# Softmax probabilities of a hybrid encoder block transposed by DMA, and the output bias added on GpSimd

## The edit

From the second group on the probabilities of both attentions are transposed by a DMA that SyncE issues, from SBUF to SBUF, in place of TensorE and ScalarE: one transfer per block of 128 queries, for attention 128 x 3072 (128 x 2048 at the ends of the sequence), for the memory attention 128 x 1024. The first group keeps the transposes on TensorE. The attention probabilities lie packed and have two buffers from the second group on, used in turn; the transposed ones keep one. The output bias is no longer a matmul of each output projection: it is spread over all partitions once, and GpSimd adds it to each loaded tile of x. The scheduler is given a cost of its own for the transposing transfers (on SyncE) and for the addition.

```diff
+    def trans_dma(out, in_, reads, writes, sem):
+        n = 1
+        for s_ in in_.shape:
+            n *= s_
+        sc.op("sp", lambda: nc.sync.dma_start_transpose(out, in_), reads=reads, writes=writes, dma=sem, nbytes=0, cost=2.0 if n < 4 * 128 * 512 else 0.4 + n * 2.3e-5)
...
-    dma("pool", bout_pad[0:1, :], b_out_d.unsqueeze(0), [], [cb2], bosem)
+    dma("pool", bout_pad[:], b_out_d.partition_broadcast(P), [], [bo_b], bosem)
...
-    Pt = view(181, 6, BF16, (8, 384))
-    PTt = [view(187 + 2 * k, 2, BF16, (8, P)) for k in range(3)]
+    Pf = view(181, 6, BF16, (3072,))
+    PTf = view(187, 6, BF16, (24, P))
+    Pg, Pg_b = mk(98, 6, BF16, 3072)
+    tr_sem = [DmaSem(nc, "tr%d" % k) for k in range(3)]
...
+    NPE = 1
...
                 dma("sp", xs[t][0], x_d[b * P:(b + 1) * P, :], [], [xs[t][1]], xres_sem[g % 2][t])
+                sc.op("pool", lambda: nc.gpsimd.tensor_tensor(xs[t][0], xs[t][0], bout_pad[:], ALU.add), reads=[bo_b], writes=[xs[t][1]], cost=2.2)
...
+            nk = len(kbs)
+            par = t % 2 if g else 0
+            Pc, Pc_b = ((Pf, Pt_b), (Pg, Pg_b))[par]
+            Pt = Pc[:, 0:8 * nk * P].rearrange("p (h n) -> p h n", h=8)
...
+            def ptr():
+                if g < NPE:
+                    for u in range(nk):
+                        bk, bkb = bank_p()
+                        pst = bk[:].bitcast(BF16).rearrange("p (h n) -> p h n", h=8)
+                        sc.op("pe", tr_group([(pst[:, i, :], Pc[:, (8 * u + i) * P:(8 * u + i + 1) * P]) for i in range(8)]),
+                              reads=[Pc_b, id_b], writes=[bkb], cost=pe_cost(8, P))
+                        sc.op("act", lambda u=u, pst=pst: nc.scalar.copy(PTf[:, 8 * u:8 * u + 8, :], pst), reads=[bkb], writes=[PTt_b], cost=1.02)
+                        give_p(bk, bkb)
+                else:
+                    trans_dma(PTf[:, 0:8 * nk, :], Pc[:, 0:8 * nk * P], [Pc_b], [PTt_b], tr_sem[0])
+                flags["PTt"] = 1
+                flags[("Pt", par)] = 0
...
-                if bias:
-                    pairs = [(ones_pad[:], bout_pad[:, u * 512:(u + 1) * 512])] + pairs
-                    rd = rd + [cb2]
...
             def p_tr():
-                bk, bkb = bank_p()
...
+                if g < NPE:
...
+                else:
+                    trans_dma(pta, pa.rearrange("p h m -> p (h m)"), [pb], [ptb], tr_sem[1])
```

More of the change, by code:

```diff
@@ L82, in op @@
         if dma is not None:
-            o.cost = self.ISSUE[e]
+            o.cost = self.ISSUE[e] if cost is None else cost
             if dma.last is not None and not dma.group:
@@ L447, in build_program @@
     sc.op("dve", lambda: nc.vector.memset(ones_pad[0:1, :], 1.0), writes=[cb2])
-    sc.op("dve", lambda: nc.vector.memset(bout_pad[:], 0.0), writes=[cb2])
+    bo_b = Buf()
     sc.op("dve", lambda: nc.vector.memset(bpad, 0.0), writes=[bpad_b])
@@ L899, in build_program @@
     qT_sem = DmaSem(nc, "qT")
-    Pt = view(181, 6, BF16, (8, 384))
-    PTt = [view(187 + 2 * k, 2, BF16, (8, P)) for k in range(3)]
+    Pf = view(181, 6, BF16, (3072,))
+    PTf = view(187, 6, BF16, (24, P))
+    Pg, Pg_b = mk(98, 6, BF16, 3072)
+    tr_sem = [DmaSem(nc, "tr%d" % k) for k in range(3)]
     p_atoms = [fresh(181 + 0.5 * k, 0.5).atoms[0] for k in range(24)]
     Pt_b = Buf(p_atoms[0:12])
-    PTt_b = [Buf(p_atoms[12 + 4 * k:16 + 4 * k]) for k in range(3)]
+    PTt_b = Buf(p_atoms[12:24])
     hTm = [(view(181 + 2 * k, 2, BF16, (KC, P)), Buf(p_atoms[4 * k:4 * k + 4])) for k in range(2)]
@@ L1071, in f @@
                     b_ = st["b"]
-                    flags["Pt"] = 1
+                    flags[("Pt", par)] = 1
                     for h2 in range(2):
@@ L1076, in f @@
                         sc.op("act", lambda bk=bk, hh=hh: nc.scalar.activation(
-                            Pt[:, hh, w0:w1], bk[:, w0:w1], AF.Exp, bias=a[:, 1, hh:hh + 1], scale=0.125, accum_out=a[:, 2, hh:hh + 1]),
-                            reads=[bkb, b_[1]], writes=[Pt_b, b_[2]], cost=0.78)
+                            Pt[:, hh, :], bk[:, w0:w1], AF.Exp, bias=a[:, 1, hh:hh + 1], scale=0.125, accum_out=a[:, 2, hh:hh + 1]),
+                            reads=[bkb, b_[1]], writes=[Pc_b, b_[2]], cost=0.78)
                         give_p(bk, bkb)
@@ L1095, in den2 @@
                 for hh in range(8):
-                    sc.op("dve", lambda hh=hh: nc.vector.tensor_scalar(Pt[:, hh, w0:w1], Pt[:, hh, w0:w1], a[:, 4, hh:hh + 1], None, ALU.mult),
-                          reads=[b_[4]], writes=[Pt_b], cost=0.33)
+                    sc.op("dve", lambda hh=hh: nc.vector.tensor_scalar(Pt[:, hh, :], Pt[:, hh, :], a[:, 4, hh:hh + 1], None, ALU.mult),
+                          reads=[b_[4]], writes=[Pc_b], cost=0.33)
                 free_asm.append((a, b_))
-            def ptr(k):
-                def f():
-                    bk, bkb = bank_p()
[L1103 to L1111, removed]
+            def ptr():
[11 more added lines that the diff above has]
+                flags[("Pt", par)] = 0
             def pv():
@@ L1115, in pv @@
                 pairs = []
-                for k in kbs:
+                PT4 = PTf[:, 0:8 * nk, :].rearrange("p (j x) n -> p j x n", j=4)
+                for n_, k in enumerate(kbs):
                     for h2 in range(2):
-                        pairs.append((vz[:, t + k, 64 * h2:64 * h2 + P], PTt[k][:, 4 * h2:4 * h2 + 4, :]))
-                sc.op("pe", mm_group(bk[:].rearrange("p (j n) -> p j n", j=4), pairs), reads=[vz_b] + [PTt_b[k] for k in kbs], writes=[bkb], cost=pe_cost(len(pairs), 512))
+                        pairs.append((vz[:, t + k, 64 * h2:64 * h2 + P], PT4[:, :, h2 * nk + n_, :]))
+                sc.op("pe", mm_group(bk[:].rearrange("p (j n) -> p j n", j=4), pairs), reads=[vz_b, PTt_b], writes=[bkb], cost=pe_cost(len(pairs), 512))
                 st["pv"] = (bk, bkb)
@@ L1129, in pt_free @@
             def pt_free():
-                return not flags.get("Pt")
+                return not flags.get(("Pt", par))
             def ptt_free():
@@ L1144, in attention, with proj @@
             add(t0 + 8.0, den2)
-            for n_, k in enumerate(kbs):
-                add(t0 + 10.0 + 0.4 * n_, ptr(k), *([banks_free(1)] + ([ptt_free] if n_ == 0 else [])))
+            add(t0 + 10.0, ptr, ptt_free, *([banks_free(1)] if g < NPE else []))
             add(t0 + 12.6, pv, banks_free(1))
             add(t0 + 13.4, pv_ev)
-        def proj(t, weights, wbufs, lhs, lhsb, bias):
+        def proj(t, weights, wbufs, lhs, lhsb):
             out = []
@@ L1174, in a @@
             def a():
-                st["b"] = proj(t, WO, [WO_b], lambda k: ymixT[:, k, t * P:(t + 1) * P], ymc_b + [yma_b[t]], True)
+                st["b"] = proj(t, WO, [WO_b], lambda k: ymixT[:, k, t * P:(t + 1) * P], ymc_b + [yma_b[t]])
             def b():
@@ L1229, in s_mm @@
             def s_mm():
-                st["s"] = proj(t, WK, WK_b, lambda k: ha[:, k, :], [hb], False)
+                st["s"] = proj(t, WK, WK_b, lambda k: ha[:, k, :], [hb])
             def s_max():
@@ L1255, in p_tr @@
             def p_tr():
[L1256 to L1261, removed]
+                if g < NPE:
+                    bk, bkb = bank_p()
+                    pst = bk[:].bitcast(BF16).rearrange("p (k n) -> p k n", k=KC)
+                    sc.op("pe", tr_group([(pst[:, 2 * h + mt, :], pa[:, h, mt * P:(mt + 1) * P]) for h in range(4) for mt in range(2)]),
+                          reads=[pb, id_b], writes=[bkb], cost=pe_cost(8, P))
+                    sc.op("act", lambda: nc.scalar.copy(pta, pst), reads=[bkb], writes=[ptb], cost=1.02)
+                    give_p(bk, bkb)
+                else:
+                    trans_dma(pta, pa.rearrange("p h m -> p (h m)"), [pb], [ptb], tr_sem[1])
             def o_mm():
-                st["o"] = proj(t, VW, VW_b, lambda k: pta[:, k, :], [ptb], False)
+                st["o"] = proj(t, VW, VW_b, lambda k: pta[:, k, :], [ptb])
                 note("mc", g, t)
@@ L1272, in mem_chain @@
             add(t0 + 8.6, s_rec)
-            add(t0 + 10.0, p_tr, banks_free(1))
+            add(t0 + 10.0, p_tr, *([banks_free(1)] if g < NPE else []))
             add(t0 + 12.4, o_mm, banks_free(2), seen("vw"))
```

## What the kernel has to compute

```python
h = rms_norm(x, g_mix)
u = h @ w_in + b_in                       # 1024 -> 1792: GLU (1024), q (512), k (128), v (128)
y_conv = silu(layer_norm(depthwise_conv31(glu(u_glu))))          # 512 channels
# 8 query heads, 2 key/value heads of 64; 128-query blocks against 3 neighbouring 128-key blocks
s = where(mask, q @ k.T * 0.125, -inf)
m = maximum(max(s), sink)
p = exp(s - m); denom = sum(p) + exp(sink - m)
y_attn = (p / denom).astype(v.dtype) @ v
x = x + (concat(y_conv, y_attn) @ w_out + b_out)
# 4 memory heads of 256 against 256 memory tokens
x = x + softmax(rms_norm(x) @ w_q @ km.T / 16) @ vm @ w_o
x = x + (silu(rms_norm(x) @ w_gate) * (rms_norm(x) @ w_up)) @ w_down   # 2816 wide
out = rms_norm(x)
```

## Baseline

| | |
|---|---|
| median of 3 executions | 2043.26 us (2042.62 to 2226.06) |
| the profiled execution, its own time | 2022.34 us |
| its span in the profile (slowest core) | 2021.1 us; the eight cores 1992.3 to 2021.1 |
| mean granted TensorE clock of the cores | 0.959 to 0.968 |
| TensorE busy | 1837.6 us (91%) |
| VectorE busy | 1105.7 us (55%) |
| ScalarE busy | 867.0 us (43%) |
| GpSimd busy | 119.3 us (6%) |
| chain that ended last | 73% TensorE, 10% DMA, 6% VectorE, 6% issue |

### One profiled run, no edit

How to read it: one execution, slowest core, us unless ns; L and a number is a source line. 1 busy time by engine, 2 the same in 40 slices (tenths; PEclk the granted TensorE clock), 3 DMA queues, 4 the chain that set the end, 5 groups by cost and what they waited for, 6 DMA issues and landing times.

```text
span 2021.1 us, 34157 instructions; the slowest of 8 cores (1992.3 to 2021.1 us)
## 1 busy us (share of the span) xinstructions
PE 1837.6 (91%) x11318; PEld 968.6 (48%) x11516; DVE 1105.7 (55%) x2422; ACT 867.0 (43%) x1753; POOL 119.3 (6%) x206
## 2 busy tenths in 40 slices
PE   2979998975775999999999999999999999999997
PEld 2535556842332444554454445444544544554443
DVE  3646665755353546744764475367547644754432
ACT  3535543543532453544445344535444553545210
POOL 1100000001001000000100000000000000000000
PEclk8989998977987999999999999999999999999999
DMA  7989864678079416322622353153316223521532
GB/s 162 192 188 204 208 158 159 154 192 233 1 132 141 148 64 212 122 103 73 217 106 92 121 200 113 62 200 136 103 64 224 105 80 128 180 100 58 188 141 99
DMA packets 80933, 281.03 MB, mean 139 GB/s; under 512 B 7159, under 2 KB 38777, under 8 KB 62872
## 3 DMA queue, kind: packets, MB, share of 16 engines
q1 hardware_dynamic: 72440, 230.40, 34.9%
q0 software_dynamic: 3712, 31.66, 11.5%
q10 hardware_dynamic: 4608, 16.78, 2.1%
HBM read 273.16 MB, written 65.10 MB: 167 GB/s over the span
## 4 chain that ended last, share of the span: by engine, by line
PE 73%; DMA 10%; issue 6%; DVE 6%; ACT 3%; SPq 1%; POOL 0%; DVEq 0%; ACTq 0%; POOLq 0%
PE bank L365 48%; PE bank L1401 15%; PE bank L373 5%; DMA arena<-s_y 2%; PE bank L745 2%; ACT arena L386 1%; DMA arena<-x 1%; PE bank L1042 1%; DMA arena<-s_out 1%; DMA s_v<-arena 1%; DMA arena<-s_gu 1%; DMA arena<-w_dw 1%; DMA s_y<-arena 1%; PE bank L485 1%; DVE asm L1060 1%
## 5 line engine op out<-in xcount | busy, mean ns | idle before, releaser
L365 PE MATMUL bank<-arena 128*128 128x512 bf16 (+1 forms) x5581 | 1268.0, 375 | 44.4 <-DMA arena<-s_out 7.6
L365 PEld LDWEIGHTS bank<-arena 128*128 128x128 bf16 x5724 | 553.7, 99 | 628.5 <-issue 58.1
L1401 PE MATMUL bank<-arena 128*128 128x512 bf16 x1370 | 316.9, 379 | 2.1 <-DVE arena L1412 0.6
L386 ACT ACTIVATE arena<-arena 128x1024 bf16<-128x1024 f32 x130 | 137.2, 1055 | 310.4 <-DVE arena L1412 148.3
L1076 ACT ACTIVATE arena<-bank,asm 128x384 bf16<-128x384 f32 (+1 forms) x256 | 146.6, 573 | 162.8 <-DVE asm L1064 123.5
L1401 PEld LDWEIGHTS bank<-arena 128*128 128x128 bf16 x1408 | 133.7, 98 | 149.7 <-issue 7.5
L1367 ACT ACTIVATE arena<-bank 128x512 f32<-128x512 f32 x176 | 105.1, 597 | 214.1 <-PE bank L365 210.2
L373 PE MATMUL bank<-ident,arena 128*128 128x128 bf16 x2080 | 157.8, 224 | 34.2 <-DVE arena L603 13.7
L373 PEld LDWEIGHTS bank<-ident,arena 128*128 128x128 bf16 x2080 | 137.0, 100 | 80.2 <-issue 47.5
L1060 DVE TENSOR_REDUCE asm<-bank 128x1 f32<-128x384 f32 (+1 forms) x256 | 139.4, 545 | 58.2 <-PE bank L1046 50.0
L392 POOL TENSOR_TENSOR stat<-stat,mhalf 128x1 f32<-128x1 f32 x130 | 79.2, 610 | 1411.2 <-DVE stat L390 1340.5
(11 more groups left out here) (83 smaller groups left out, 1265.0 us busy)
## 6 DMA issues: line engine op xcount, KB each, us to landing
arena<-s_gu SPq DMA_DIRECT2D x88, 1024.0 KB, 5.7
arena<-x SPq DMA_DIRECT2D x64, 512.0 KB, 9.5
arena<-s_wd SPq DMA_DIRECT2D x32, 1024.0 KB, 4.9
out<-arena ACTq DMA_DIRECT2D x32, 512.0 KB, 6.0
arena<-s_wd SPq DMA_DIRECT2D x16, 768.0 KB, 4.2
s_gu<-w_gate_up POOLq DMA_DIRECT2D x11, 1024.0 KB, 11.1
s_mem<-w_memory POOLq DMA_DIRECT2D x8, 1024.0 KB, 13.6
arena<-s_mem SPq DMA_DIRECT2D x8, 1024.0 KB, 7.3
```

The source lines that it names most:

```text
L365: ins = nc.tensor.matmul(out_ap, l, r, start=(k == 0), stop=(k == n - 1))
L386: sc.op("act", lambda: nc.scalar.activation(junk, src, AF.Square, accum_out=st[:, 0:1]), reads=[srcb], writes=[junkb, stb], cost=1.26)
L1401: sc.op("pe", lambda t=t, bk=bk: nc.tensor.matmul(bk[:], actT[:, c, t * P:(t + 1) * P], w3[:, c - c0, :], start=(c == 0), stop=(c == NFC - ...
```

## Expected

TensorE was taken to bound the later groups; 10.85 us off each of seven groups (76 us) and about 2 us off the first turn 2043 into 1965. With about 1 us per group given back: 1972 us, range 1945 to 2050.

## Measured

The edit cost 0.75% of the run time.

The changed kernel took 2061.64 us in the median against 2044.33 us before, 20 executions of each; the ratio is 1.0075 (95% interval 1.0044 to 1.0107), so slower by a little under 1%. In some executions of either kernel the cores of one die show a lower granted clock and take longer; every ratio here compares the executions without it. The forecast was 1972 us. The profiled execution took 2069.59 us, its slowest core 2068.4 us, the others 2017.0 to 2054.8 us.

The account below looks back on a forecast made before the run.

Parts of the forecast that it names:

- Work taken from TensorE there should come off the time nearly one for one.: Later groups: TensorE is busy 175.75 of 180 us at full clock, so removed work shortens the time nearly equally.
- The saved work, 10.85 us a group: Per overlapped group: 128 transposes at 0.070 us save 9.0 us of TensorE, eight bias matmuls 1.85 us.
- fall on an engine that is nearly idle: Output bias: four GpSimd additions per group, on a nearly idle engine; no time was charged for them.
- The transfers, taken as two to three times 4.5 us: Transposing DMA: 768 KB takes 4.5 us at a weight load's rate, two to three times that for small elements.
- The 35.7% that I set beside 24 MB: DMA traffic per group: about 4 MB added beside 24 MB that took 35.7% of the DMA engines.
- my guess that the transfers themselves stay hidden: SyncE's queue: feed-forward matmuls hide most transfer delay behind four weight slots; only about 1 us per group given back.
- The rival in my prediction: TensorE waits for late transposes: 24 us exposed per group against 10.85 saved, about 2134 us; slower by over 2%, 0.16.
- the full saving: Each of the seven groups prepared beside another group's feed-forward, the first overlapped one included, saves 10.85 us.

## Looking back

### Why the prediction was wrong

The main cause of the measured outcome: the work did leave TensorE, but each group no longer ended with TensorE. Part P of the next group became the longer chain, and at every hand-over (where one group's feed-forward ends and the next begins) TensorE stood waiting for it and for VectorE: idle 10.3 us a group instead of 2.9, with the granted clock at 0.98 over the group instead of 1.00. Two things in the change were shown to cost time. GpSimd's additions of the bias hold VectorE up in the 30 us after the hand-over; cut to one column, with every engine's order kept, they give back 4.0 us a group, and the ratio falls from 1.0075 to 0.998. And the instruction order was laid for transposing transfers that take 11.4 us; laid for 7.5 us, without the additions, a group is 1.6 us shorter again and the ratio falls further to 0.9906 (on the slowest cores TensorE is idle 6.1 us a group in both, so this gain is in shorter busy time, at a clock of 0.99 instead of 0.98). Kernels with the one-column addition leave the bias out of the other columns, so they show what a part costs and are no kernels to use.

**"Work taken from TensorE there should come off the time nearly one for one."** This step failed. It was read from 175.75 us busy of 180, but a chain with 13 us of slack lay beside TensorE (the last norm of part P ended so much ahead of the feed-forward), and the change both shortened the feed-forward's side and lengthened that chain. Of the 8.9 us that could be had per group (worked out in the next paragraph), none came: 185.6 us before, 188.0 us after. Where they went: 185.6 less 8.9 is 176.7 us, and the 11.3 us above that are 7.4 us more idle time and 4.0 us more busy time than the remaining work should take (177.7 us instead of 182.7 - 8.9). A clock of 0.98 over 178 us accounts for about 3.6 us of the latter, an estimate.

**The saved work, 10.85 us a group.** Mis-sized by a fifth. I divided the busy time of the transposes, 13.5 us, by 192. In the stream eight transposes hold the next matmul back by 0.45 us (1124.54 to 1124.99 us in the kernel before), 0.056 us each, so 128 are 7.2 us; a bias matmul holds its place for 0.21 us, eight are 1.7 us.

**The GpSimd additions, said to "fall on an engine that is nearly idle".** This was the term that was missing: I put them at nothing. GpSimd was idle, but VectorE is not independent of it: a scaling of 0.30 us took up to 2.26 us beside an addition of 2.13 us. By the Trainium skill, "SBUF — State Buffer", section "SBUF: two separate sides", VectorE and GpSimd share a pair of ports that whichever starts first locks for its whole instruction, where VectorE runs in a two-port mode or has two SBUF inputs. The trace agrees, with 0.30 us against 2.26 us for the SBUF operation, a second one that ends at 998.05 us when the additions end at 997.94 us, and an unchanged 0.67 us for one that reads PSUM; which of the two conditions the scaling meets no row says. With all transposes kept on TensorE, so with nothing of the DMA in it, the additions alone took a group from 184.6 to 189.8 us.

**The transfers, taken as two to three times 4.5 us.** Alone they are faster than that: a lone transfer of 768 KB landed after 4.6 us, and the longest from 700 us on after 10.2 us. Cutting each to 128 x 128 with the order kept left the middle groups at 188.7 us (ratio 1.0099), so neither their length nor their traffic is what the change paid for there. (The 35.7% that I set beside 24 MB belongs to 21.66 MB; nothing hangs on it.) What counts is the place that the order gives to the matmul behind them. With the additions cut, an order laid for 11.4 us gave 2025.78 us, for 7.5 us 2010.36 us, for 4.6 us 2096.27 us. Too generous, part P grows and TensorE waits at the hand-over; too tight, TensorE waits for the transfer, 10.4 us a group. On the generous side my guess that the transfers themselves stay hidden was right: in the changed kernel TensorE waited 2.3 us in all for them from 700 us on. The rival in my prediction, TensorE waiting for late transposes, was this second side; the changed kernel sits on the first.

**The first overlapped group.** I gave it the full saving; it got 0.8 us. This group was not TensorE's to begin with: before the change TensorE was idle 31 of its 203 us. In the changed kernel its first transfer landed 32.5 us after its issue, beside weight conversions on the software queue that themselves took 18 to 28 us, and TensorE waited 20.0 us for it. That wait is not what held the group, though: with the transfers cut to 128 x 128 it was gone, TensorE waited 28.3 us for VectorE in its place, and the group ended at about the same time (781.2 us, and 782.5 us with whole transfers; the slowest core of each).

What stays open: of the 11.3 us a group by which the changed kernel missed the 176.7 us, the additions account for 4.0 and the order for 1.6; the other 5.7 no run explains. Even with the transfers cut to 128 x 128, an order laid for 4.6 us and no full additions a group takes 180.5 to 182.5 us. The rows show 1 to 3 us of waits for transfers, about 3 us for VectorE and a clock of 0.98 to 1.00 in it; no run separated these. That the idle time is what lowers the clock is a reading of their coming together in the same slices, not the result of a run.

### What to carry to other kernels

Before work is taken from an engine that is busy 98% of the time, look for the chain that ends next, at the places where one stage hands over to the other, and how much slack it has; here it was 13 us in a group of 185 us, and the change used it up. Where the order is fixed at build time, the duration assumed for a transfer moves other work: compare it with the landing times in the trace, whose spread matters as much as the median. An idle GpSimd is not free for elementwise work on SBUF if VectorE is the busiest engine at that moment.

### What the runs showed of the hardware

A transposing transfer from SBUF to SBUF of 128 x 3072 in bf16 was shown at 287 to 291 GB/s while it ran alone (slices of the stretch from 1003 to 1012 us of the changed kernel):
```profile
GB/s 0 0 0 0 0 0 0 88 288 288 291 290 291 290 288 289 288 287 287 217 15 0 0 0 0 0 0 0 0 0 73 36 0 146 146 109 146 364 400 364
```
The Trainium skill, "Advanced Engine Details and Errata", section "X-Bar Transpose (TRN2)", expects 350 to 400 GB/s; this case's slices stay below that. SyncE's issue of such a transfer took 3.07 us there and up to 7.6 us from 700 us on, against 0.32 us for a lone 1 MB load.

A very small VectorE operation is held up too: the 128 x 2 operation with two SBUF operands (L1079), 0.16 us in most places, took 1.41 us at 1179.06 us beside an addition.

In the changed kernel TensorE's granted clock was 1.00 up to the hand-over, where TensorE idled 3.00 and then 1.52 us, and 0.91 in the two 20 us slices that follow. With the additions cut to one column it was 0.83 in the first such slice and 1.00 in the second. Between the levels of 1.2 and 2.4 GHz, 0.83 in the mean is a third of the slice at the lower one, an estimate.
